# First chunks of w_in in one slot per quarter, the third block of columns later, no filling products, loads six blocks ahead

### What does this kernel compute?

```python
proj = h @ w_in                  # h = rmsnorm(x): 2048 -> a | gate | xb, 1024 each
u = a * sigmoid(gate)
c = silu(layernorm(depthwise_conv31(history ++ u)))       # 8 heads of 128
p = multiscale_pool(history ++ xb) @ w_pool               # windows 2, 4, 8, 16
x = x + concat(c, p) @ w_out
x = x + relu(rmsnorm(x) @ w_up)**2 @ w_down               # 2048 -> 8192 -> 2048
y = rmsnorm(x)
```

### What does the change do?

The four quarters of the first four blocks each lie in one ring slot, the last quarter in two halves with a semaphore each (before, every quarter was spread over all four slots). The eight loads of xs0 are issued without a wait between them; xs2 is loaded after the second part of xs1. Its scaling, its squares and their sum move into the second stage, as do its products (after chunk 11 in place of 7). The 28 products whose results nothing reads are dropped. A ring slot is reloaded, up to w_out, once the block six earlier in the order is done, in place of nine.

```diff
-JOIN, SUM0, SUM2 = 5, 1, 7
+JOIN, SUM0, SUM2 = 5, 1, 11
-        WQ = view(o_ring, BF16, 4 * D).rearrange("p (n q e) -> p n q e", n=4, q=4)
+        WQ = [r.rearrange("p (n c e) -> p n c e", n=4, c=4) for r in RING[0:3]]
+        WQ += [RING[3][:, 1024 * h:1024 * h + 1024].rearrange("p (n c e) -> p n c e", n=4, c=2) for h in range(2)]
+        WFIRST = [(c // 4, c % 4) if c < 12 else (3 + (c - 12) // 2, c % 2) for c in range(16)]
+
+        def first_weights(n, c):
+            part, k = WFIRST[c]
+            return WQ[part][:, n, k, :]
...
+        LAST[0:4] = [max(LAST[0:4])] * 4
...
             for i in range(8):
                 eng.dma_start(out=XS0[:, 2 * i:2 * i + 2, :], ...).then_inc(s_x0[i], 16)
-                if i == 3:
-                    eng.dma_start(out=XS2, ...).then_inc(s_x2, 16)
-                    eng.wait_ge(s_wq[0], 16)
             eng.wait_ge(s_wq[2], 16)
             for i in range(8):
                 eng.dma_start(out=XS1[:, 2 * i:2 * i + 2, :], ...).then_inc(s_x1[i], 16)
+                if i == 1:
+                    eng.dma_start(out=XS2, ...).then_inc(s_x2, 16)
...
                 if b >= NR:
-                    eng.wait_ge(s_unit, LAST[b - NR])
+                    eng.wait_ge(s_unit, LAST[b - (6 if b < BLK_UP else NR)])
...
-            for q in range(4):
-                eng.dma_start(out=WQ[:, :, q, :], in_=wq_d[q]...).then_inc(s_wq[q], 16)
+            for q in range(5):
+                dst = RING[q] if q < 3 else RING[3][:, 1024 * (q - 3):1024 * (q - 2)]
+                src = wq_d[q] if q < 3 else wq_d[3, :, 1024 * (q - 3):1024 * (q - 2)]
+                eng.dma_start(out=dst, in_=src).then_inc(s_wq[q], 16)
...
-                for k in range(2 if c < 14 else 0):
-                    eng.matmul(bank(BANK[("ss", 0, 0)]), W16[k][:, c, :], HT[:, c, 0:512], start=True, stop=True)
...
 # ScalarE: squares of xs2, from the first stage (p == 4) to the second (p == 3)
 # VectorE:
             for p in range(8):
                 prepare(0, p)
-                if p == 4:
-                    prepare_last()
             for p in range(8):
                 prepare(1, p)
                 if p == 1:
                     gate(0, 0)
                     gate(1, 0)
                 if p == 2:
+                    scale_last()
+                if p == 3:
                     scale_a(0, 0)
-                if p == 3:
+                if p == 4:
+                    sum_last()
+                if p == 5:
                     scale_a(1, 0)
-                if p == 6:
-                    for step in (gate, scale_a):
-                        for j in range(2):
-                            step(j, 2)
-            for step in (gate, scale_a):
-                for j in range(2):
-                    step(j, 1)
+            for tb in (2, 1):
+                for step in (gate, scale_a):
+                    for j in range(2):
+                        step(j, tb)
```

More of the change, by code:

```diff
@@ L280, in build @@
         HTD, SQN, ACN = {}, {}, {}
[L281 to L286, removed]
+        for p in range(8):
+            HTD[(0, p)], SQN[(0, p)], ACN[(0, p)] = p + 1, p + 1, p
+            HTD[(1, p)] = p + 9 + (p >= 3)
+            SQN[(1, p)] = p + 9 + (p >= 4)
+            ACN[(1, p)] = p + 7 + 4 * (p >= 4)
+        HTD[2], SQN[2], ACN[2] = 12, 13, 14
         GI = {jt: n + 1 for n, jt in enumerate(GATE_ORDER)}
@@ L299, in build @@
         s_wl = [sem("w_late_in%d" % i) for i in range(NLATE)]
-        s_wq = [sem("w_first_in%d" % i) for i in range(4)]
+        s_wq = [sem("w_first_in%d" % i) for i in range(5)]
         s_x0 = [sem("x0_in%d" % i) for i in range(8)]
@@ L326, in sync_program @@
                 eng.dma_start(out=XS0[:, 2 * i:2 * i + 2, :], in_=xs0_d[i].rearrange("p (c t) -> p c t", c=2)).then_inc(s_x0[i], 16)
-                if i == 3:
-                    eng.dma_start(out=XS2, in_=xs2_d.rearrange("p (c t) -> p c t", c=16)).then_inc(s_x2, 16)
-                    eng.wait_ge(s_wq[0], 16)
             eng.wait_ge(s_wq[2], 16)
@@ L333, in sync_program @@
                 eng.dma_start(out=XS1[:, 2 * i:2 * i + 2, :], in_=xs1_d[i].rearrange("p (c t) -> p c t", c=2)).then_inc(s_x1[i], 16)
+                if i == 1:
+                    eng.dma_start(out=XS2, in_=xs2_d.rearrange("p (c t) -> p c t", c=16)).then_inc(s_x2, 16)
             eng.dma_start(out=PRM, in_=prm_d.rearrange("p (j k) -> p j k", j=8)).then_inc(s_par, 16)
@@ L422, in sig_times_rs @@
                                   ).then_inc(s_sgr, 1)
-            for q in range(4):
-                eng.dma_start(out=WQ[:, :, q, :], in_=wq_d[q].rearrange("p (n e) -> p n e", n=4)).then_inc(s_wq[q], 16)
+            for q in range(5):
+                dst = RING[q] if q < 3 else RING[3][:, 1024 * (q - 3):1024 * (q - 2)]
+                src = wq_d[q] if q < 3 else wq_d[3, :, 1024 * (q - 3):1024 * (q - 2)]
+                eng.dma_start(out=dst, in_=src).then_inc(s_wq[q], 16)
             eng.memset(onesf, 1.0).then_inc(s_const, 1)
@@ L502, in tensor_program @@
             for c in range(16):
-                if c % 4 == 0:
-                    eng.wait_ge(s_wq[c // 4], 16)
+                if WFIRST[c][1] == 0:
+                    eng.wait_ge(s_wq[WFIRST[c][0]], 16)
                 scaled(0, c)
@@ L507, in tensor_program @@
                     b = begin((kind, j, 0))
-                    ins = eng.matmul(bank(b), W16[n][:, c, :], HT[:, c, 0:512], start=(c == 0), stop=(c == 15))
+                    ins = eng.matmul(bank(b), first_weights(n, c), HT[:, c, 0:512], start=(c == 0), stop=(c == 15))
                     if c == 15:
                         ins.then_inc(s_unit, 1)
-                for k in range(2 if c < 14 else 0):
-                    eng.matmul(bank(BANK[("ss", 0, 0)]), W16[k][:, c, :], HT[:, c, 0:512], start=True, stop=True)
             for c in range(16):
@@ L521, in tensor_program @@
                     for k in range(JOIN + 1) if n == 3 and c == JOIN else (c,):
-                        ins = eng.matmul(bank(b), W16[n][:, k, :], HT[:, k, 512:1024], start=(k == 0), stop=(k == 15))
+                        ins = eng.matmul(bank(b), first_weights(n, k), HT[:, k, 512:1024], start=(k == 0), stop=(k == 15))
                     if c == 15:
@@ L530, in tensor_program @@
                     eng.matmul(bank(b, 94), onesf, ACC2, start=True, stop=True).then_inc(s_unit, 1)
+                    eng.wait_ge(s_htd, HTD[2])
                     b = begin("four")
@@ L533, in tensor_program @@
                         for k in range(16):
-                            ins = eng.matmul(bank(b)[:, 94 * n:94 * n + 94], W16[n][:, k, :], HT[:, k, 1024:NCOL], start=(k == 0),
+                            ins = eng.matmul(bank(b)[:, 94 * n:94 * n + 94], first_weights(n, k), HT[:, k, 1024:NCOL], start=(k == 0),
                                              stop=(k == 15))
@@ L775, in scalar_program @@
                 prepare(0, p)
-                if p == 4:
-                    eng.wait_ge(s_x2, 16)
-                    eng.activation(out=SQ2.rearrange("p (c t) -> p c t", c=16), in_=XS2, func=AF.Square).then_inc(s_sq, 1)
             for p in range(8):
@@ L782, in scalar_program @@
                     rsqrt_row(0, 0)
-                if p == 5:
+                if p == 3:
+                    eng.wait_ge(s_x2, 16)
+                    eng.activation(out=SQ2.rearrange("p (c t) -> p c t", c=16), in_=XS2, func=AF.Square).then_inc(s_sq, 1)
+                if p == 6:
                     rsqrt_row(0, 2)
@@ L946, in prepare, with scale_last @@
                     add_square(ACCP[tb], SQP[i % 2], SQN[(tb, i)])
-            def prepare_last():
+            def scale_last():
                 eng.wait_ge(s_x2, 16)
@@ L951, in prepare_last, with sum_last @@
                                   ).then_inc(s_htd, 1)
+            def sum_last():
                 for h in (8, 4, 2, 1):
@@ L1249 @@
     wq = f(win[0:4].reshape(4, 128, 4, 512).transpose(2, 1, 0, 3).reshape(4, 128, D))
+    wq[3] = wq[3].reshape(128, 4, 2, 256).transpose(0, 2, 1, 3).reshape(128, D)
     win = f(win[4:])
```

### What does the profiler show before the change?

How to read it: one execution, slowest core, us unless ns; L and a number is a source line. 1 busy time by engine, 2 the same in 40 slices (tenths; PEclk the granted TensorE clock), 3 DMA queues, 4 the chain that set the end, 5 groups by cost and what they waited for, 6 DMA issues and landing times.

```text
span 1354.4 us, 23375 instructions; the slowest of 8 cores (1350.2 to 1354.4 us)
## 1 busy us (share of the span) xinstructions
PE 1315.5 (97%) x9250; PEld 664.8 (49%) x9250; DVE 446.5 (33%) x795; ACT 316.4 (23%) x581; POOL 113.7 (8%) x205
## 2 busy tenths in 40 slices
PE   4999999799999999999999999999999999999997
PEld 1455454344444444444444444444444444445566
DVE  3696555544332221222212122121221212222366
ACT  3636475443341120000211000011100001111123
POOL 1111122000000000000000000000000000001000
PEclk9999999899999999999999999999999999999999
DMA  9997574777458434444343444434444344447024
GB/s 222 215 176 153 105 121 100 163 222 174 71 102 134 75 66 79 66 75 72 69 78 65 76 71 70 78 65 77 69 72 78 64 77 69 73 77 127 1 106 160
DMA packets 43755, 135.96 MB, mean 100 GB/s; under 512 B 4688, under 2 KB 13008, under 8 KB 43216
## 3 DMA queue, kind: packets, MB, share of 16 engines
q0 software_dynamic: 27024, 89.73, 40.9%
q1 hardware_dynamic: 16624, 44.73, 11.1%
HBM read 201.37 MB, written 12.11 MB: 158 GB/s over the span
## 4 chain that ended last, share of the span: by engine, by line
PE 94%; DMA 3%; DVE 1%; issue 1%; ACT 1%; SPq 0%; DVEq 0%; ACTq 0%; POOLq 0%
PE psum L642 35%; PE psum L652 26%; PE psum L479 10%; PE psum L593 9%; PE psum L665 8%; PE psum L562 2%; DMA arena<-arena 1%; DMA arena<-w_first 1%; PE psum L508 1%; PE psum L522 1%; PE psum L513 0%; PE psum L586 0%; DVE arena L1179 0%; PE psum L541 0%; PE psum L569 0%
## 5 line engine op out<-in xcount | busy, mean ns | idle before, releaser
L642 PE MATMUL psum<-arena 128*128 128x512 bf16 (+1 forms) x3072 | 472.9, 317 | 0.0
L652 PE MATMUL psum<-arena 128*128 128x512 bf16 (+1 forms) x2304 | 354.4, 317 | 0.0
L642 PEld LDWEIGHTS psum<-arena 128*128 128x128 bf16 x3072 | 230.4, 98 | 242.1 <-issue 1.1
L652 PEld LDWEIGHTS psum<-arena 128*128 128x128 bf16 x2304 | 172.9, 98 | 181.3
L873 ACT ACTIVATE arena<-arena 128x512 bf16<-128x512 f32 (+1 forms) x192 | 90.1, 500 | 733.4 <-DVE arena L1162 733.4
L1162 DVE SCALAR_TENSOR_TENSOR arena<-psum,arena 128x512 f32<-128x512 f32 (+1 forms) x192 | 97.1, 532 | 375.0 <-PE psum L642 369.7
L1135 DVE TENSOR_TENSOR arena<-psum,arena 128x512 f32<-128x512 f32 (+1 forms) x192 | 98.0, 533 | 340.4 <-PE psum L652 280.7
L479 PE MATMUL psum<-arena 128*128 128x512 bf16 (+1 forms) x944 | 152.4, 322 | 0.0
L665 PE MATMUL psum<-arena 128*128 128x128 bf16 (+2 forms) x1024 | 119.3, 279 | 1.0 <-ACT arena L873 1.0
L593 PE MATMUL psum<-arena 128*128 128x512 bf16 (+1 forms) x768 | 118.3, 317 | 0.3 <-DVE arena L1020 0.3
L479 PEld LDWEIGHTS psum<-arena 128*128 128x128 bf16 x944 | 75.6, 98 | 75.8 <-issue 2.2
(11 more groups left out here) (91 smaller groups left out, 515.8 us busy)
## 6 DMA issues: line engine op xcount, KB each, us to landing
arena<-w_up POOLq DMA_DIRECT2D x64, 512.0 KB, 5.2
arena<-w_down POOLq DMA_DIRECT2D x64, 512.0 KB, 5.1
arena<-arena SPq DMA_DIRECT2D x32, 400.0 KB, 7.4
arena<-w_in POOLq DMA_DIRECT2D x20, 512.0 KB, 10.6
arena<-xs SPq DMA_DIRECT2D x16, 512.0 KB, 10.8
arena<-w_out POOLq DMA_DIRECT2D x16, 512.0 KB, 16.2
arena<-xr SPq DMA_DIRECT2D x3, 2176.0 KB, 26.7
y<-arena SPq DMA_DIRECT2D x8, 640.0 KB, 3.2
```

Source lines behind the costliest of these rows:

```text
L642: ins = eng.matmul(bank(b, n), W16[slot][:, c, :], H2T[:, c, c0:c0 + n], start=(c == 0), stop=(c == 15))
L652: ins = eng.matmul(bank(b, n), W16[slot][:, f, :], AT[:, f, c0:c0 + n], start=(f == 0), stop=(f == 15))
```

### How fast was the old version?

| | before |
|---|---|
| device time, three runs, us | 1357.14, 1482.81, 1601.82 |
| profiled execution, us | 1355.4 |
| its span, slowest core, us | 1354.4 |
| TensorE busy | 1315.5 us, 97% |
| VectorE, ScalarE, GpSimd busy | 33%, 23%, 8% |
| DMA busy in 0:20, 20:40, 40:60 us | 0.88, 1.06, 1.01 |
| TensorE granted clock in 220:260, 260:300 us | 0.91, 0.96 |
| chain that ended last | PE 94%, DMA 3% |

### What did the forecast say?

TensorE, busy 97% of the span, was taken to bound the kernel, so only its waits and extra products could be won. 1357.1 - 4.5 (opening) - 10 (end of the projections) gave about 1343 us, range 1331 to 1357.

### Faster or slower?

Run time stayed within half a per cent, down by 0.22%.

The change made the kernel faster by 0.22%: the ratio of its time to that of the kernel before is 0.9978, with a 95% interval of 0.9969 to 0.9987, about 3 us of 1357. The profiled execution took 1354.35 us, with a span of 1353.3 us on its slowest core, core 5.

What follows compares the result with a forecast made beforehand.

Steps and rivals of the forecast that it cites:

- a wait before the last convolution: End of the projections: TensorE's 6.6 us wait for four copies vanishes; with 2.2 of the convolution and about 1 after, some 10 us.
- the opening: First stages: TensorE starts at 18.38 us, at half speed, with filling products; the first stage ends at 34 to 35, not 40.2.
- about half as many blocks stand before the copies, so the wait should vanish: Before the last convolution: loads only six blocks ahead put fewer w_out blocks before the four copies, removing the 6.6 us wait.
- the stage then ends when its loads end: First stage: without filling, with plain quarter blocks and the third block of columns moved, it ends at 34 to 35 us.
- 4 to 5 us stay: Opening: the gain left after VectorE's added second-stage work and the later xs1 loads give a part back.
- VectorE's added work there: Second stage: VectorE's added work, with the later loads of xs1, gives back a part of the opening's gain.
- the filling: First stage: 28 products mixed into the first 64, pairs of 0.43 us, 6.0 us in all, which the change drops.
- The way to slower that was named: Both opening stages: no filling and xs0 loads competing with w_first keep TensorE at half speed, losing some 15 us; copies late.

### Why was the prediction wrong?

The forecast was 1343 us, some 14 us faster: 10 us from a wait before the last convolution and 4.5 from the opening. The change brought 3 us. The main cause of the outcome: the loads of w_out still stand in the way of the four copies of u that the last convolution waits for, on most cores, and the slowest core sets the time. Holding w_out back until those copies had landed, two lines in the kernel before and nothing else of the change, brought some 9 us (ratio 0.9933, 0.9914 to 0.9953). The same two lines on top of the change brought the ratio to 0.9927. The opening brought nothing.

**Right: what the stall is and what it costs.** The prediction read the 19.40 us of copies, the 6.6 us wait and the cold convolution (6.17 us for 90 products against 3.92 for 91) as the work of the w_out burst, worth some 10 us. With the burst out of the way the wait was gone on all eight cores, the convolution took 3.91 us, and 9 to 10 us came back.

**Wrong: "about half as many blocks stand before the copies, so the wait should vanish".** The count was right, three blocks of w_out in place of six, but the wait did not vanish. With the loads six blocks ahead alone, on the kernel before, it fell from 5.0 to 6.6 us to 1.5 to 4.5 us, still on all cores, and the gain was 2.3 us in place of some 10. Two things were left out. With no block of w_out ahead of them the copies took 11 to 13 us, and TensorE asks for them about 15 us after their issue (231.33 to 246.4 us), so the room for weight traffic is 2 to 4 us, while three blocks were still issued ahead and one or two beside. And the time of a transfer does not depend on the core alone: in the same 4 us of the program, with the DMA engines fully busy, a core that came there late moved 142 GB/s, and one that came 3 us earlier 198. Of two neighbouring cores the one that issued its copies earlier waited less, in all four pairs of the changed kernel and in all four with the loads six ahead alone. In 28 pairs of neighbours of the changed kernel never did both come under 1349 us, while 12 of 168 other pairs of cores did. So a core's stall goes with its neighbour's timing, and gains on three cores, at 1343 to 1345 us, do not reach the metric. That the two take bandwidth from each other fits these numbers; it was not shown, since no run stopped one core of a pair. The Trainium skill, in HBM Reference, Specifications (TRN2), says that the two cores of a pair share the bandwidth of their memory; the rates here count what was moved, not what each pair read, so they do not prove it.

**Wrong: "the stage then ends when its loads end", at 34 to 35 us.** The first stage ended at 37.4 us on the slowest core, in place of 40.2. The first quarter of weights landed early enough for TensorE to start at 12.4 us in place of 18.4, but TensorE then waited 7.1 us for scaled parts of xs0. The last of these waits ended at 28.66 us, with 32 of the 64 products still to do, so the stage ended with the products and not with the loads. Nor did the products run at full speed, 0.216 us each: the first 16 took 5.34 us in place of 3.5, and the last 32 took 8.75 in place of 6.9, with the clock at 0.70 in 28:32 us. Which part of the new load order made the parts of xs0 late (the packed quarters, or all of xs0 issued at once) was not tested apart.

**Wrong: "4 to 5 us stay" of the opening.** The new opening alone measured 0.9998 (0.9987 to 1.0009). What the first stage gained the second gave back: it grew from 20.5 us to 23.6 us on the quick cores and to 25.2 on the slowest. The prediction named VectorE's added work there, and by its sum gave it and the later loads about 1 us; it is 3.1 to 4.8 us. The timeline of the changed kernel's slowest core shows how:

```profile
44.77 1.72 DVE L960 TENSOR_TENSOR arena<-arena 128x1504 bf16<-128x1504 f32 x1
...
50.26 2.42 DVE L968 TENSOR_TENSOR arena<-arena 128x752 f32<-128x752 f32 x4
...
52.59 0.52 DVE L953 TENSOR_SCALAR arena<-arena 128x512 bf16<-128x512 f32 x1
...
53.25 1.68 PE L531 MATMUL psum<-arena 128*128 128x512 bf16 x4 [2.20 <-DVE arena L953]
```

The scaling and the sums of the third block, 1.72 and 2.42 us, now stand in VectorE's queue ahead of the scaling that TensorE needs for chunk 11, and TensorE waits 2.2 us. On the five late cores the clock is down around that wait (0.58 to 0.86 in 52:56 us, against 1.00 on cores 1, 3 and 7), and their second stage is 1.6 to 1.7 us longer than on those three. With the block put back into the first stage the second took 20.5 us again, but the first ended 4 to 5 us later.

**Wrong in size: the filling.** The 28 products for filling were counted as 6 us of TensorE on the way to the end. In the new opening they run mostly in time in which TensorE would wait for xs0: with them back in the changed kernel the first stage's sum came at 37.7 to 40.2 us against 37.2 to 39.2, and the ratio was 0.9989 (0.9979 to 1.0000) against 0.9978 (0.9969 to 0.9987). No run dropped them from the old opening alone.

**The way to slower that was named**, TensorE at half speed in the opening and late copies, about 1370 us, did not come. The clock does fall in the opening, but the last 32 products of the first stage lose 1.9 us, and the second stage on the late cores 1.6 to 1.7 us, far from the 15 us feared; and the copies land on the slowest core as late as before (252.85 and 252.76 us), not later.

### What carries over to other kernels?

When a transfer that the bottleneck waits for stands behind a burst of transfers that nobody needs yet, hold the burst on the transfer itself, not on a smaller look-ahead: halving the burst brought a quarter of what the order brought (2.3 us of some 9). With several cores, read the wait on every core, since the cores that keep the stall set the time: here five of eight kept it, and the metric moved by 3 us. And work moved off one stage's critical engine is to be priced in the queue of the stage that it moves to, including the wait that it causes there and the clock behind that wait.

### What did the runs show of the hardware?

- In the same 4 us of the program, with a DMA share of 1.05 and 1.06, 142 GB/s were moved on one core and 198 on another; the fully busy share did not tell the rate here.
- Where weight loads and copies met, a core's wait went with its neighbour's: in the changed kernel and with the loads six ahead alone, the spans of neighbours had a correlation of -0.5 and -0.7, those of other cores of -0.04 and -0.03. Which resource they share was not shown.
- A TensorE wait of 2.2 us at the same place was followed by a granted clock of 0.68 on core 5 and by 1.00 on core 7 of the same execution. What tells them apart was not found.
- The clock also fell without a long wait: in the kernel before with the copies first, no wait of the slowest core in 215:300 us was longer than 0.4 us, yet its clock fell to 0.73 in 254:258 us, while it was 1.00 there on the other seven. Why was not found.
